# Two-slab groups of expert weights in 4 and 16 KB pieces, and results of jobs stored by slot

**Profile.** The page is one execution under the profiler, slowest core; times in us unless marked ns, Lnnn a source line. Parts: engine busy times, 40 slices in busy tenths (PEclk is TensorE's granted clock), DMA queues, the critical chain, the costliest instruction groups (busy, mean ns, idle before and its releaser), DMA issues.

```text
span 1368.3 us, 18345 instructions
## 1 busy us (share of the span) xinstructions
PE 1297.8 (95%) x6517; PEld 1000.5 (73%) x6517; DVE 966.8 (71%) x1193; ACT 834.2 (61%) x1011; POOL 107.4 (8%) x124
## 2 busy tenths in 40 slices
PE   9999999999999999867676899999999999999998
PEld 7888999988888787322222688888888888888886
DVE  7876555568959996000000799999999999999998
ACT  6676444456758776000000677877787787778776
POOL 1010000000230130100000300020020002001100
PEclk9999999999999999999999999999999999999999
DMA  9943543633657999999999999999999999999990
GB/s 347 361 178 131 185 154 124 240 130 123 247 200 291 343 341 352 346 394 394 395 395 404 366 392 396 378 382 394 397 368 391 399 382 375 394 397 368 391 398 35
DMA packets 185831, 433.60 MB, mean 317 GB/s; under 512 B 6637, under 2 KB 14593, under 8 KB 185777
## 3 DMA queue, kind: packets, MB, share of 16 engines
q1 hardware_dynamic: 181808, 422.82, 82.6%
q0 software_dynamic: 3968, 10.06, 3.2%
HBM read 425.15 MB, written 9.98 MB: 318 GB/s over the span
## 4 chain that ended last, share of the span: by engine, by line
PE 78%; SPq 14%; DVE 3%; DMA 2%; issue 1%; ACT 1%; DVEq 0%; ACTq 0%
PE psum L881 19%; PE psum L877 19%; PE psum L876 18%; SPq L636 12%; PE psum L870 6%; PE psum L872 5%; PE psum L871 5%; DMA raw_ring<-in_moe_w_gate 2%; DVE w_lo L462 2%; SPq L604 2%; PE psum L1495 1%; PE psum L1534 1%; PE psum L911 0%; PE psum L1073 0%; PE psum L1059 0%
## 5 line engine op out<-in xcount | busy, mean ns | idle before, releaser
L462 DVE TENSOR_TENSOR w_lo<-raw_ring,w_hi 128x1024 fp32r<-128x1024 f32 x506 | 605.0, 1223 | 71.2 <-ACT w_hi L457 64.9
L457 ACT ACTIVATE w_hi<-raw_ring 128x1024 fp32r<-128x1024 f32 x507 | 532.9, 1060 | 163.5 <-PE psum L881 131.8
L876 PE MATMUL psum<-w_hi,xg_hi 128*128 128x512 f32 x672 | 267.9, 399 | 5.7 <-ACT w_hi L457 5.5
L877 PE MATMUL psum<-w_hi,xg_lo 128*128 128x512 f32 x672 | 265.5, 395 | 0.0
L881 PE MATMUL psum<-w_lo,xg_hi 128*128 128x512 f32 x672 | 212.1, 396 | 1.3 <-DVE w_lo L462 1.2
L444 DVE TENSOR_TENSOR w_lo<-raw_ring,w_hi 128x1024 fp32r<-128x1024 f32 x124 | 151.7, 1230 | 77.3 <-ACT w_hi L436 76.4
L436 ACT ACTIVATE w_hi<-raw_ring 128x1024 fp32r<-128x1024 f32 x124 | 130.9, 1059 | 99.8 <-PE psum L872 73.1
L876 PEld LDWEIGHTS psum<-w_hi,xg_hi 128*128 128x128 f32 x672 | 126.2, 188 | 37.5 <-issue 4.0
L881 PEld LDWEIGHTS psum<-w_lo,xg_hi 128*128 128x128 f32 x672 | 125.8, 188 | 33.5 <-DVE w_lo L462 3.6
L877 PEld LDWEIGHTS psum<-w_hi,xg_lo 128*128 128x128 f32 x672 | 126.4, 188 | 29.1
L876 PE MATMUL psum<-w_hi,moe_hT_hi 128*128 128x512 f32 x336 | 133.5, 397 | 0.0
(11 more groups left out here) (344 smaller groups left out, 1618.1 us busy)
## 6 DMA issues: line engine op xcount, KB each, us to landing
raw_ring<-in_moe_w_gate SPq DMA_DIRECT2D x42, 2048.0 KB, 19.5
raw_ring<-in_moe_w_up SPq DMA_DIRECT2D x42, 2048.0 KB, 22.2
raw_ring<-in_moe_w_down SPq DMA_DIRECT2D x42, 2048.0 KB, 19.3
raw_ring<-in_moe_w_gate SPq DMA_DIRECT2D x28, 1024.0 KB, 14.9
raw_ring<-in_moe_w_up SPq DMA_DIRECT2D x28, 1024.0 KB, 14.3
raw_ring<-in_moe_w_down SPq DMA_DIRECT2D x28, 1024.0 KB, 15.6
raw_ring<-in_ffn_w_gate SPq DMA_DIRECT2D x5, 2048.0 KB, 11.1
raw_ring<-in_ffn_w_up SPq DMA_DIRECT2D x5, 2048.0 KB, 11.1
```

The source lines that it names most:

```text
L457: act.activation(wh[:, v % SPLITS, :], moe_raw(i, q), ACT.Copy).then_inc(hi_ready, 1)
L462: dve.tensor_tensor(wl[:, v % SPLITS, :], moe_raw(i, q), wh[:, v % SPLITS, :].bitcast(F32), ALU.subtract).then_inc(lo_ready, 1)
L876: pe.matmul(out_, sh, mh_, start=start, stop=False)
L877: return pe.matmul(out_, sl, mh_, start=False, stop=False)
```

**Starting point.**

| | before |
|---|---|
| median of 3 runs | 1370.56 us (1370.47 to 1370.61) |
| the profiled execution's own time | 1370.11 us |
| its span in the profile | 1368.3 us |
| TensorE busy | 1297.8 us (95%) |
| VectorE busy | 966.8 us (71%) |
| ScalarE busy | 834.2 us (61%) |
| GpSimd busy | 107.4 us (8%) |
| moved by DMA | 433.60 MB, mean 317 GB/s |
| queue of the weights (q1) | 181808 packets, 422.82 MB |

**Task.**

```python
def swiglu(h, wg, wu, wd):
    return (jax.nn.silu(h @ wg) * (h @ wu)) @ wd

def moe_swiglu(h, router_w, wg, wu, wd):            # h: 256 x 1024
    logits = jnp.einsum('bsd,de->bse', h, router_w, ...)
    top_val, top_idx = lax.top_k(logits, TOP_K)      # TOP_K = 2, N_EXPERTS = 8
    gates = jax.nn.softmax(top_val, axis=-1)
    ...
    for e in range(N_EXPERTS):                       # wg, wu: 1024 x 3584, wd: 3584 x 1024
        out = out + gate[..., e:e + 1] * swiglu(h, wg[e], wu[e], wd[e])
```

**Modification.** A slab pair is now one group: a gate or up tile of a group holds half of the 1024 input rows and 1024 columns (two slabs), where it held all rows and 512 columns; one contiguous piece in HBM is thus 4 KB where it was 2 KB (the last, seventh slab stays alone, with 2 KB). A down tile holds the same 512 rows as before, but a partition takes four neighbouring rows, 16 KB in one piece (8 KB in the pair job, which loads by halves), where it took four separate rows of 4 KB. The order of the hidden columns in `mh` is changed to match, in the instruction that multiplies gate by up; that one and the Silu now do a group at a time. The result of each job is stored by one plain DMA to a table by job and slot, which zeros filled earlier in the kernel (11 DMAs from a buffer of 1 KB for each partition); in the last job four indirect DMAs gather its rows and add them to the residual in SBUF. In the first attention, part of the last projection of V is moved to after the second pair of scores.

```diff
-        job_steps = [("g", 0), ("u", 0), ("g", 1), ("u", 1)]
-        for i in range(2, SLABS):
-            job_steps += [("g", i), ("u", i), ("d", i - 2)]
-        job_steps += [("d", SLABS - 2), ("d", SLABS - 1)]
-        TURNS = (SLABS + 1) // 2
+        groups = [tuple(range(i, min(i + 2, SLABS))) for i in range(0, SLABS, 2)]
+        TURNS = len(groups)
+        job_steps = []
+        for g, slabs in enumerate(groups):
+            for kind in ("g", "u"):
+                job_steps += [(kind, g, part) for part in range(len(slabs))]
+            if g > 0:
+                job_steps += [("d", i, 0) for i in groups[g - 1]]
+        job_steps += [("d", i, 0) for i in groups[-1]]
+        turn_steps = {job_steps.index(("g", g + 1, 0)): g for g in range(TURNS - 1)}
+        LAST_TURN = job_steps.index(("d", SLABS - 2, 0))
+        LAST_GATE, LAST_UP = job_steps.index(("g", TURNS - 1, 0)), job_steps.index(("u", TURNS - 1, 0))
+
+        def projected(v, q, r):
+
+            kind, g, part = job_steps[v]
+            b = 0 if kind == "g" else 2
+            if len(groups[g]) == 2:
+                return b + r, 4 * part + q
+            return b, 2 * q + r
+
+        def group_complete(v):
+
+            kind, g, part = job_steps[v]
+            return kind != "d" and part == len(groups[g]) - 1
...
-        score_banks = [(0,), (1,), (2,), (3,), (0, 1), (2, 3), (0, 1), (2, 3)]
+        score_banks = [(0,), (1,), (5,), (7,), (0, 1), (2, 3), (0, 1), (2, 3)]
...
-            def expert_tile(e, kind, s, slot):
-
+            def expert_tile(e, v, slot):
+
+                kind, g, part = job_steps[v]
                 if kind == "d":
-                    src = moe_w_down[0, e, s * SLAB:(s + 1) * SLAB, :]
-                    dst = raw[:, slot, :].rearrange("p (k f) -> p k f", k=4)
+                    nrow, rows = 4, "(p k)"
+                    src = moe_w_down[0, e, g * SLAB:(g + 1) * SLAB, :]
                 else:
+                    n = len(groups[g])
+                    nrow, rows = KD // n, "(k p)"
                     w = moe_w_gate if kind == "g" else moe_w_up
-                    src = w[0, e, :, s * SLAB:(s + 1) * SLAB]
-                    dst = raw[:, slot, :].rearrange("p (k f) -> p k f", k=KD)
+                    c = groups[g][0] * SLAB
+                    src = w[0, e, part * nrow * P:(part + 1) * nrow * P, c:c + n * SLAB]
+                dst = raw[:, slot, :].rearrange("p (k f) -> p k f", k=nrow)
                 if len(src.shape) == 3:
-                    return dst, src.rearrange("o (k p) f -> p (o k) f", p=P)
-                return dst, src.rearrange("(k p) f -> p k f", p=P)
+                    return dst, src.rearrange(f"o {rows} f -> p (o k) f", p=P)
+                return dst, src.rearrange(f"{rows} f -> p k f", p=P)
...
-            def store_rows():
-
-                sp.wait_ge(res_added, 12)
-                sp.dma_start(sums[0:SEQ, :].rearrange("(t p) d -> p t d", p=P), xres[:, :, :]).then_inc(sums_begun, 16)
-                sp.dma_start(sums[SEQ:SEQ + P, :], xres[:, 0, :]).then_inc(sums_begun, 16)
...
-            sp.wait_ge(sums_free, later + (1 + PAIRS))
-            sp.dma_start(xres[:, :, :], sums[0:SEQ, :].rearrange("(t p) d -> p t d", p=P)).then_inc(sums_loaded, 16)
...
+            pool.wait_ge(pT_done, 8)
+            pool.memset(nothing[:, :], 0.0).then_inc(nothing_ready, 1)
+            pool.wait_ge(nothing_ready, 1)
+            by_slot = results.rearrange("(p j) d -> p j d", j=JCOLS)
+            for j in range(JCOLS):
+                pool.dma_start(by_slot[:, j, :].rearrange("p (a f) -> p a f", a=QUADS),
+                               nothing[:, :].unsqueeze(1).broadcast_to([P, QUADS, QD])).then_inc(results_cleared, 16)
...
-            def add_rows(n):
+            def add_results(n):
 
                 pool.indirect_dma_start(
-                    out=sums[:, :], out_offset=bass.IndirectOffsetOnAxis(ap=home_row[:, n:n + 1], axis=0),
-                    in_=y[:, :], in_offset=None, bounds_check=SEQ + P - 1, oob_is_err=True,
-                    compute_op=ALU.add).then_inc(rows_summed, 16)
-
-            pool.wait_ge(sums_begun, 32)
-            pool.memset(spare[:, 0:1], 0.0).then_inc(sums_free, 1)
+                    out=xres[:, n // 2, :], out_offset=None, in_=results[:, :],
+                    in_offset=bass.IndirectOffsetOnAxis(ap=table_row[:, n:n + 1], axis=0),
+                    bounds_check=P * JCOLS - 1, oob_is_err=True, compute_op=ALU.add).then_inc(results_added, 16)
...
-                pool.wait_ge(home_ready, one)
                 pool.wait_ge(y_act, one)
-                add_rows(0)
-                added_half = pool.snap(pool.to_reg(32 * j - 16))
-                pool.wait_ge(zeroed, 1)
-                pool.wait_ge(rows_summed, added_half)
-                add_rows(1)
+                pool.dma_start(by_slot[:, bass.ds(j - 1, 1), :].rearrange("p j d -> p (j d)"), y[:, :]).then_inc(y_stored, 16)
                 pool.tensor_copy(rt[:, T_GSLOT:T_GSLOT + 1], rt[:, bass.ds(j + T_SGATE, 1)]).then_inc(gate_row_ready, 1)
-                added = pool.snap(pool.to_reg(32 * j))
-                pool.wait_ge(zeroed, 1)
-                pool.wait_ge(rows_summed, added)
-                pool.memset(spare[:, 0:1], 0.0).then_inc(sums_free, 1)
-                pool.tensor_copy(home_row[:, :], homes[:, :, bass.ds(j, 1)].rearrange("p h j -> p (h j)")).then_inc(home_ready, 1)
                 halves = pool.snap(pool.to_reg(2 * j))
                 pool.wait_ge(zeroed, 1)
                 pool.wait_ge(xg_turned, halves)
...
+            later = pool.value_load(meta[0:1, META - 1:META], min_val=SINGLES, max_val=JOBS_MAX - 1 - PAIRS)
+            stored = pool.snap(pool.to_reg(16 * later + 16 * PAIRS))
+            pool.wait_ge(zeroed, 1)
+            pool.wait_ge(y_stored, stored)
+            for c in range(2):
+                for t in range(TT):
+                    if c == 1:
+                        pool.wait_ge(results_added, 16 * TT)
+                    add_results(2 * t + c)
...
+            def last_v_rows(first_row, end_row):
+
+                u = U_V4L + 1
+                _, r0, n, _, w = units[u]
+                parts = [(r, tt, slice(tt * P, tt * P + P)) for r in range(first_row, end_row) for tt in range(TT)]
+                pe.wait_ge(hi_ready, u + 1)
+                for r, tt, sl in parts:
+                    by_high(ps[:, 2 + tt, 0:w], act_hi[:, r0 + r, sl], act_lo[:, r0 + r, sl], part(wh, u, w)[:, r, :], False)
+                pe.wait_ge(lo_ready, u + 1)
+                for r, tt, sl in parts:
+                    mm = by_low(ps[:, 2 + tt, 0:w], act_hi[:, r0 + r, sl], part(wl, u, w)[:, r, :], r0 + r == KD - 1)
+                if end_row == n:
+                    mm.then_inc(unit_used, 1)
...
-                pe.wait_ge(proj_act, 6)
-                pe.wait_ge(v_last, 1)
                 scores_pair(1)
+                last_v_rows(2, 4)
                 gmlp()
                 scores_pair(2)
...
+            def buffers_free(j, v):
+
+                kind, g, part = job_steps[v]
+                if g > 0 and part == 0 and kind != "d":
+                    pe.wait_ge(silu_ready if kind == "g" else h_ready, TURNS * j + g)
...
-                                    b = (0 if kind == "g" else 2) + i % 2
+                                    b, k = projected(v, q, r)
...
+            def gate_silu(j, g):
+
+                if g > 0:
+                    act.wait_ge(h_ready, TURNS * j + g)
+                n = len(groups[g])
+                act.activation(msg[:, 0:n, :], ps[:, 0:n, :], ACT.Silu).then_inc(silu_ready, 1)
...
-            def gate_times_up(j, v, i, s):
-
-                dve.wait_ge(silu_ready, SLABS * j + (i + 1))
+            def gate_times_up(j, v, g, s):
+
+                dve.wait_ge(silu_ready, TURNS * j + (g + 1))
                 if s is None:
                     dve.wait_ge(pair_step_used, pair_steps_before(j) + v + 1)
                 else:
                     dve.wait_ge(unit_used, s * JOB_UNITS + (U_MOE + 4 * v + 4))
-                if i >= 2:
-                    dve.wait_ge(hT_done, TURNS * j + i // 2)
-                dve.tensor_tensor(mh[:, i % 2, :], msg[:, i % 2, :], bank(2 + i % 2), ALU.mult).then_inc(h_ready, 1)
+                if g > 0:
+                    dve.wait_ge(hT_done, TURNS * j + g)
+                n = len(groups[g])
+                dve.tensor_tensor(mh[:, 0:n, :].rearrange("p n (c f) -> p n f c", c=4),
+                                  msg[:, 0:n, :].rearrange("p n (f c) -> p n f c", c=4),
+                                  ps[:, 2:2 + n, :].rearrange("p n (f c) -> p n f c", c=4), ALU.mult).then_inc(h_ready, 1)
```

More of the change, by code:

```diff
@@ L78 @@
 C_TOK = C_LT + 64
[L79 to L82, removed]
+C_QUAD = C_TOK + 2
+C_COLS = C_QUAD + 1
 QUADS, QROWS = 4, 32
@@ L628, in pair_loads @@
                             sp.wait_ge(lo_ready, U_MOE + (JOB_TILES - RING + t + 1) * (TILE // UNIT))
```

(187 more changed lines are left out.)

92 lines of the change are left out of this document (32 added, 60 removed).

**Effect.** Faster: a run takes 0.63% less time than it did.

| | before | after |
|---|---|---|
| median | 1370.51 us, 4 runs (1370.39 to 1370.61) | 1361.58 us, 4 runs (1360.95 to 1363.42) |
| ratio to before | | 0.9937, 95% interval 0.992 to 0.9954 |
| the profiled execution's own time | 1370.11 us | 1361.78 us |
| its span | 1368.3 us | 1360.1 us |

The kernel became 8.9 us faster. First the page after: busy times, the packets of the weight queue (q1) and of GpSimd's queue (q0), and the group of the product of gate and up.

A forecast was written before the change was run, and what follows sets the result against it. The prediction took the DMA weight stream to bound the pair job and TensorE the single jobs. From 1370.6 us it took 7.5 for larger pieces and 2 for dropped additions: 1361 us, 8 times in 10 between 1350 and 1371.

The forecast's parts named there:

- What bounds the kernel, and where: Pair job waits on the full DMA stream, single jobs on TensorE; only about 559 to 778 us, 219 us, can shorten.
- The larger pieces: Weight stream in the pair job: over half the packets go, the stream gains 3 to 4%, 6.5 to 9 us.
- The row additions: Pair job's stretch: two 0.5 MB additions per result become one store, leaving out about 1 MB, some 2 us.
- VectorE's slack: Single jobs: VectorE's 11 us of slack in 140 should hold the long gate and up product with strided write.
- Attention and clearing: Off the path: reordered V rows given 0 us; 5.8 MB of clearing under a stage where DMA engines aren't full.
- The sum: Whole kernel: 1370.6 us minus 7.5 for the pieces minus 2 for the additions is 1361 us.
- The strongest way to the other side: VectorE falls behind in five single jobs: 20 us lost against 9 won, ending at 1381; slower by over 0.2%: 0.12.

**Why the prediction was right, and where its terms were off.**

**What bounds the kernel, and where.** The pair job is the one that computes two experts side by side with the weights taken straight from the ring; the single jobs behind it compute one expert each. The prediction was that only the stretch in which the weight stream sets the pace, about 559 to 778 us, can get shorter, and that the single jobs behind it keep TensorE's pace. That is what the traces show: from the first turn of h (its transposes by TensorE) in the first single job to the end the kernel took 582.5 us before and 582.7 after (1368.3 less 785.8, and 1360.1 less 777.4), while the stage from the pair job's first product to that turn fell from 244.6 to 230.8 us.

**The larger pieces: the main cause of the gain.** The prediction gave them 3 to 4% of the stream's rate and 6.5 to 9 us of the pair job's stretch. The stream went from 395 to 411 GB/s, 4% (before and after, 560 to 740 us; the third field is TensorE's busy time, the last three are granted clock, DMA share and GB/s):

```profile
560.00:740.00 180.00, 129.56 (x582) 46.06 (x578) 8.71 (x13) 7.01 (x12) 4.62 (x7) 1.00 1.04 395
```

```profile
560.00:740.00 180.00, 138.34 (x624) 48.12 (x620) 11.44 (x11) 7.10 (x10) 0.00 (x0) 1.00 1.02 411
```

With all tiles cut small again and the product of gate and up written in plain order the kernel took 1365.5 us, and with large pieces and the plain product 1359.2 us: the pieces are worth 6.4 us of the time. In the pair job's stage they are worth 7.8 us (238.8 and 231.0), as forecast, and 1.6 us went back in job 0 (122.7 and 124.3), which the prediction had left out. With only gate and up put back to 2 KB the stream ran at 399 GB/s and the kernel took 1367.9 us, 6.3 us more than the change as it stands. The three rates lie nearly on one line: by the sizes of the pieces, the pair job has 4.07, 3.66 and 2.27 pieces for each 10,000 bytes (before; gate and up small; after), and one of 16 engines needs 405, 401 and 389 ns for 10,000 bytes at 395, 399 and 411 GB/s. From this comes an estimate of some 9 ns for each piece, on top of a rate of some 433 GB/s without pieces. The Trainium skill, page "DMA: Bandwidth & Descriptors", section "Where 436 GB/s comes from", puts the ceiling of the 16 SBUF ports at 435 GB/s, and its section "Why small descriptors are slow (HBM only)" says that each packet has a fixed overhead; both agree with these rates, the size of the overhead being the trace's. The first of these sections also has the HBM side bind at about 358 GB/s for a core. Here one core moved 411 GB/s, and the measurement decides.

The size was in part luck. The prediction expected over half of the packets to go; the queue went from 181808 to 112256, 38% fewer, and the pair job has 44% fewer pieces. The 3 to 4 ns in each 100 ns of engine time that it put on the packets had no row behind them. By the estimate above the pieces cost some 9 ns in each 100 before the change, and 4 of them went with it.

**The row additions: right in sign, too small.** The prediction gave 2 us to the additions that are gone, by counting bytes (1 MB). By all that the traces show this term was too small. With small pieces, at the old rate, the kernel was still 5.1 us faster than before (1365.5 against 1370.7 us in the same rounds), and its pair stage 5.8 us shorter. Bytes mislead here: two additions of 0.5 MB each held the equivalent of 5.3 us of all 16 DMA engines, in a window where the engines were full, whereas 1.05 MB at 395 GB/s are 2.7 us. In the kernel with small pieces the weights got 2.68 MB more through the stage than before, and 2.26 MB of it in the two windows of some 20 us in which the kernel before ran its additions. That the 5 us are all theirs was still not isolated by a run; the groups of two slabs and the reordered V rows are in them too.

**VectorE's slack: held where it was looked at, not in job 0.** The prediction was that the longer product with its strided write is absorbed, since VectorE has 11 us of slack in 140 in the single jobs. There it was absorbed: TensorE stayed busy 140 of 140 us (1060 to 1200 us) with VectorE at 129.79. This step failed for job 0, the first expert's, which the prediction left out of the sum. There VectorE also does the routing, and was busy 48.68 of 50 us before the change (the fifth field):

```profile
450.00:500.00 50.00, 48.84 (x214) 38.94 (x213) 48.68 (x77) 37.97 (x38) 15.06 (x13) 1.00 0.97 356
```

Job 0 took 126.3 us instead of 122.3. The product takes 2.0 us with the strided write and 1.2 without; with it made plain job 0 took 124.3 us, and the kernel 1359.2, 2.4 us less. And VectorE stood still 4.5 us for the load of the slot table; with the step that reads it one tile later job 0 took 124.2 us, and the kernel 1358.7, 2.8 us less. In both runs 0.9 us of the difference arose ahead of job 0, in code that is the same, so each cost is worth some 2 us.

**Attention and clearing.** The prediction gave both nothing. The first product of job 0 came 1.4 us later after the change; in the four variants, which all have the same clearing and the same attention, it came 0.5 to 1.0 us later than before. Where this went was not isolated. The last gather of results was issued at 1264.7 us and gathers land in some 13 us, long before the end at 1360.1.

**The sum.** Forecast were 7.5 us from the pieces and 2 from the additions, 1361 us. The runs show 6.4 us from the pieces and about 5 from the rest of the change with the plain product, less 2.4 for the strided write, where 8.9 were measured (1370.5 to 1361.6 us). These three are differences along one chain of kernels, so they add up by themselves and prove nothing of the working. By stages of the two traces the pair job's stage gave 13.8 us, where the forecast had 9.5; job 0 took back 4.0, what lies ahead of it 1.4 and the end 0.2. So the total came out right in part by luck: a gain larger than forecast, mainly in the term of 2, met a cost ahead of the pair job that the sum didn't have.

**The strongest way to the other side** was VectorE falling behind in each of five single jobs, 20 us. It did not come; its mechanism was real, but only in the one job where VectorE had no slack.

**What to carry to other kernels.**

Where a stage runs at the pace of the weight stream, count the pieces as well as the bytes: here going from 2 and 4 KB pieces to 4 and 8 KB gave the stream 4%. Price a DMA that adds to memory by the engine time that the queue's row shows (here 5.3 us for 1.05 MB), not by its bytes; that this alone was the other 5 us is argued here and not isolated. And look for slack of an engine in each stage on its own: 8% in the steady jobs said nothing of the first job, where the same engine had 3%, and there a longer instruction and a load that came later cost some 2 us each.

**What the runs showed of the hardware.**

- A small load through GpSimd's queue lands later when the weights beside it come in large pieces. The five loads of the slot table (11 KB) took 5.3 us (median, issue to landing) before and 5.1 with small pieces, but 7.0 when the down tiles alone had 16 KB pieces, and 7.3 after the change. The row of the DMA view, of small pieces, of small gate and up pieces, and of the changed kernel:

```profile
routing<-slot_table POOLq DMA_DIRECT2D x5, 11.0 KB, 5.1
```

```profile
routing<-slot_table POOLq DMA_DIRECT2D x5, 11.0 KB, 7.0
```

```profile
routing<-slot_table POOLq DMA_DIRECT2D x5, 11.0 KB, 7.3
```

- On VectorE a product of 128x1024 float32 elements took 1.21 us with a plain write to SBUF and 2.06 us when neighbouring elements are written 512 bytes apart. The Trainium skill, page "SBUF — State Buffer", in its part on the DMA port swizzle, says that accesses which leave a 16-byte line each time pay a penalty; this trace agrees, with a factor of 1.7.
- Four indirect DMAs that gather 512 KB each and add it in SBUF took 12.9 us to land (median; 9.9 in the kernel with all pieces small), where the additions of the same size into HBM took 9.0 us before the change; the first are off the path.
